# Latent branch: the gate product's second half chunk stands behind the up-projections, which take the score banks

**Trace summary.** How to read it: one execution, slowest core, us unless ns; L and a number is a source line. 1 busy time by engine, 2 the same in 40 slices (tenths; PEclk the granted TensorE clock), 3 DMA queues, 4 the chain that set the end, 5 groups by cost and what they waited for, 6 DMA issues and landing times.

```text
span 1902.5 us, 21391 instructions
## 1 busy us (share of the span) xinstructions
PE 1723.5 (91%) x8338; PEld 1246.2 (66%) x8338; DVE 763.3 (40%) x1501; ACT 544.8 (29%) x943; POOL 503.9 (26%) x282
## 2 busy tenths in 40 slices
PE   7999988799997899999899999679989998899888
PEld 6686675434343786788567886468768685588676
DVE  3443022321213536403564333453585614454453
ACT  1310012000001226412463233332233522443442
POOL 0220000000003432013630343211351434726623
PEclk9999999799999899999999999889999999899999
DMA  8653401899995230013102225502314233033522
GB/s 299 222 199 133 143 35 68 336 405 404 395 412 221 67 133 23 23 59 114 45 1 89 67 89 177 177 24 88 120 45 134 88 101 115 23 122 99 199 78 89
DMA packets 90427, 269.12 MB, mean 141 GB/s; under 512 B 5344, under 2 KB 9696, under 8 KB 83680
## 3 DMA queue, kind: packets, MB, share of 16 engines
q1 hardware_dynamic: 90336, 267.85, 38.4%
HBM read 266.79 MB, written 1.05 MB: 141 GB/s over the span
## 4 chain that ended last, share of the span: by engine, by line
PE 80%; DVE 9%; ACT 3%; POOL 3%; issue 3%; DMA 1%; POOLq 0%; DVEq 0%; SPq 0%; ACTq 0%
PE bank L387 10%; PE bank L389 10%; PE bank L388 10%; PE bank L458 7%; PE bank L446 7%; PE bank L702 6%; PE bank L469 6%; PE bank L849 5%; PE bank L722 3%; PE bank L930 2%; PE bank L932 2%; PE bank L931 2%; PE bank L677 2%; PE bank L818 2%; PE bank L733 1%
## 5 line engine op out<-in xcount | busy, mean ns | idle before, releaser
L387 PE MATMUL bank<-split_ring,h_hi 128*128 128x512 f32 (+2 forms) x896 | 347.0, 387 | 25.3 <-DVE h_lo L1432 10.3
L388 PE MATMUL bank<-split_ring,h_hi 128*128 128x512 f32 (+2 forms) x896 | 344.3, 384 | 0.0
L389 PE MATMUL bank<-split_ring,h_lo 128*128 128x512 f32 (+2 forms) x896 | 343.9, 384 | 0.0
L2203 POOL TENSOR_TENSOR split_ring<-weights_qt_kt,split_ring 128x2048 fp32r<-128x2048 f32 (+2 forms) x38 | 163.6, 4309 | 447.0 <-ACT split_ring L976 445.3
L387 PEld LDWEIGHTS bank<-split_ring,h_hi 128*128 128x128 f32 x896 | 170.8, 191 | 59.4 <-DVE h_lo L1432 11.7
L389 PEld LDWEIGHTS bank<-split_ring,h_lo 128*128 128x128 f32 x896 | 170.8, 191 | 31.7
L388 PEld LDWEIGHTS bank<-split_ring,h_hi 128*128 128x128 f32 x896 | 171.0, 191 | 30.9
L2170 POOL TENSOR_TENSOR small<-small 128x1 f32<-128x1 f32 (+3 forms) x59 | 61.3, 1040 | 449.3 <-DVE small L1385 206.5
L469 PE MATMUL bank<-const,probs 128*128 128x128 f32 x608 | 107.8, 299 | 63.3 <-ACT probs L976 43.2
L469 PEld LDWEIGHTS bank<-const,probs 128*128 128x128 f32 x608 | 71.6, 149 | 131.1 <-ACT probs L976 98.7
L849 PE MATMUL bank<-v,probs 128*128 128x128 f32 x960 | 145.4, 294 | 0.0
(11 more groups left out here) (261 smaller groups left out, 2427.0 us busy)
## 6 DMA issues: line engine op xcount, KB each, us to landing
weights_qt_kt<-in_w_in SPq DMA_DIRECT2D x60, 1024.0 KB, 5.1
weights_qt_kt<-in_w_gate_flat SPq DMA_DIRECT2D x16, 2048.0 KB, 10.5
weights_qt_kt<-in_w_up_flat SPq DMA_DIRECT2D x16, 2048.0 KB, 13.8
weights_qt_kt<-in_w_down_flat SPq DMA_DIRECT2D x16, 2048.0 KB, 13.1
weights_qt_kt<-in_w_ada SPq DMA_DIRECT2D x12, 2048.0 KB, 8.1
weights_qt_kt<-in_w_in SPq DMA_DIRECT2D x7, 2048.0 KB, 9.6
weights_qt_kt<-in_w_br SPq DMA_DIRECT2D x12, 1024.0 KB, 7.5
weights_qt_kt<-in_w_kv SPq DMA_DIRECT2D x4, 2048.0 KB, 8.1
```

The lines of the kernel that those rows point to most:

```text
L387: nc.tensor.matmul(out, h_hi, w_hi[:, c, :], start=(kt == 0), stop=False)
L388: nc.tensor.matmul(out, h_hi, w_lo[:, c, :], start=False, stop=False)
L389: mm = nc.tensor.matmul(out, h_lo, w_hi[:, c, :], start=False, stop=(kt == KT_D - 1))
L2203: g.tensor_tensor(k.split_ring[:, slot, 0:n], k.pool6[:, slot * SLOT:slot * SLOT + n], k.split_ring[:, slot, HALF:HALF + n].bitcast(F32), ...
```

**Old kernel.**

| what | us |
| --- | --- |
| time before, median of 3 | 1899.71 |
| the profiled execution, its time and its span | 1904.93, 1902.5 |
| TensorE busy in the span, mean granted clock | 1723.5 (91%), 0.967 |
| layer 0: gate product, start of its first matmul to start of the latent transposes | 872.95 to 894.76 (96 matmuls) |
| layer 0: first up-projection of queries; of keys and values; end of the last one | 899.74; 916.19; 932.72 |
| layer 1: gate product, start to start of the latent transposes | 1577.16 to 1594.26 (48 matmuls) |
| layer 1: first up-projection of queries; of keys and values; end of the last one | 1597.97; 1605.82; 1621.47 |
| granted clock, layer 0, 932.6 to 939.0 / 939.0 to 943.0 / 943.0 to 947.0 | 1.00 / 0.58 / 1.00 |
| granted clock, layer 1, 1581.0 to 1584.4 / 1587.6 to 1590.7 / 1598.0 to 1602.0 | 1.00 / 0.50 / 1.00 |
| granted clock, layer 1, 1630.4 to 1635.0 / 1635.0 to 1639.5 / 1640.0 to 1644.0 | 0.50 / 0.50 / 0.50 |

**Reference program.**

```python
(na_q, na_k, na_v, cq, ckv, k_rope, dq, dk, dv, z, gm) = jnp.split(h @ w_in_l, split_points, axis=-1)
mq = (rms_norm_2(cq, mla_cq_g) @ w_uq_l).reshape(lead + (MLA_HEADS, MLA_QK))        # 384 -> 8 x 96
kv = (rms_norm_2(ckv, mla_ckv_g) @ w_ukv_l).reshape(lead + (MLA_HEADS, MLA_NOPE + MLA_V))  # 256 -> 1024
k_nope, mv = kv[..., :MLA_NOPE], kv[..., MLA_NOPE:]
mk = rms_norm_2(jnp.concatenate([k_nope, k_r], axis=-1), mla_k_g)
mq = rms_norm_2(mq, mla_q_g)
...
o_mla = blocked_queries(lambda qb: softmax_attend(qb, m_k_all, m_v_all, MLA_SCALE), m_q)
...
y = (jax.nn.sigmoid(g_na) * ((o_na * jax.nn.silu(z_na)) @ w_br_l[0])
     + jax.nn.sigmoid(g_mla) * ((o_mla * jax.nn.silu(z_mla)) @ w_br_l[1])
     + jax.nn.sigmoid(g_diff) * ((o_diff * jax.nn.silu(z_diff)) @ w_br_l[2]))
```

**Change tried.** TensorE does only the first half chunk of the latent branch's gate product where the whole stood; the second half chunk follows behind all up-projections, ahead of the transposes of the key heads, and adds to the same banks. Those banks (G and O) stay held meanwhile, so the up-projections of this branch alternate between the score banks S0 and S1. ScalarE's Silu of the gate product moves behind its copies of the up-projections. VectorE's, GpSimd's and SyncE's programs are the same.

```diff
+    def latent_bank(signal, *key):
+        turn[0] += 1
+        return use("S%d" % (turn[0] % 2), signal, *key)
+
-    def gemm_rows(key, kt, cols, lhs, groups, out_cols=None):
+    def gemm_rows(key, kt, cols, lhs, groups, pick=gemm_bank):
         wt = weights(key, kt, cols)
         for step, tile, c0, n, reader in groups:
-            bank = gemm_bank(*reader)
+            bank = pick(*reader)
...
         for b, branch in enumerate(BRANCHES):
+            def gate_half(part, banks):
+
+                for t in tiles_of(l, "q"):
+                    if part == 0:
+                        banks[t] = k.bank_of["z", l, b, t] = split_bank(k.z_read, l, b, t)
+                    mm = split_tile(("z", l, b), part, 512, t, banks[t], (k.h_hi, k.h_lo))
+                    if part == 1:
+                        mm.then_inc(k.gemm_done.sem, k.gemm_done.step("z", l, b, t))
+                if part == 0:
+                    mm.then_inc(k.gemm_done.sem, k.gemm_done.step("first", "z", l, b))
+
...
                 project("mla", "cq", "q", cols=384)
-                gate_product()
+                z_banks = {}
+                gate_half(0, z_banks)
                 for part, kind, n in (("ckv", "kv", 2), ("cq", "q", 3)):
...
-                               for half in range(2)])
+                               for half in range(2)], pick=latent_bank)
...
-                           for t in late for half in range(2)])
+                           for t in late for half in range(2)], pick=latent_bank)
                 for t in early:
                     keys_values(t)
                 for t in late:
                     turn_heads("mla", "q", t)
                     keys_values(t)
+                gate_half(1, z_banks)
                 for t in early + late:
                     turn_heads("mla", "k", t)
...  (ScalarE)
                 project("mla", "cq", "q", ("z", l, b, "s1"))
-                gate(b)
                 early, late = mla_tiles(l)
...
                 for t in late:
                     turn_heads("mla", "q", t)
                     keys_values(t)
+                gate(b)
                 for t in early + late:
                     turn_heads("mla", "k", t)
```

**Predicted.** The prediction took TensorE to bound the kernel, running dry behind the up-projections. Gains of 4.4 us in layer 0 and nearly 4.4 in layer 1 were summed to about 8.6 us, giving 1891.2 us, range 1885.5 to 1898.

**Effect.** Change in run time: -0.34%.

The changed kernel took 1892.87 us, the median of 20 runs, against 1898.71 us for the kernel before, 20 runs as well. The ratio is 0.9966 with a 95% interval of 0.9953 to 0.998: 6.5 us faster, between 3.8 and 8.9; the two medians themselves lie 5.8 us apart. The runs lie between 1885.5 and 1901.3 us after and between 1896.1 and 1905.0 us before; one run of each, of 3520 and of 2952 us, was disturbed and is left out of these bounds and of the ratio. The profiled execution of after lies near the lower end of its runs, 1887.96 us, and that of before at the upper end, 1904.93 us, so the two spans differ by 17.0 us, more than the change is worth.

The account below looks back on a forecast made before the run.

Parts of the forecast that it names:

- way to faster: Behind the up-projections: half the gate product (10.9 us layer 0, 5.4 layer 1) moves into TensorE's wait for key heads.
- two terms of 4.4 us: Layer 0: first scores at 940.5 instead of 944.88, 4.4 us gained; layer 1: earlier, faster scores, nearly 4.4 us.
- Step 1: Ahead of the up-projections: VectorE's last latent norm limits them; 9.4 and 3.8 us earlier, TensorE idling some 2 and 5.
- Step 2: Layer 0, up-projections to first scores: key heads ready when the half product ends; first scores 4.4 us earlier.
- Step 3: Layer 1, key heads to scores: scores begin some 2.5 us earlier and take 1.9 us less at full clock, nearly 4.4.
- The strongest way to slower: Both layers: low clock from new idle lasts through all query products, adding some 22 us, about 1913 us; slower: 0.04.
- Loads: Next gate's weights: their loads start later, but still ahead of GpSimd's turn for them; no size given.

**Why the prediction was right in sum, and where its steps missed.**

The prediction was 1891.2 us, a gain of some 8.6 us from 1899.71; measured were 1892.87 us against 1898.71, a ratio of 0.9966 (0.9953 to 0.998), which is 6.5 us, or 5.8 between the medians. The way to faster that it named was there. Of its 8.6 us a quarter did not come (its own two terms of 4.4 us add to 8.8), because it counted full clock where the clock is uncertain. That the forecast lies within 2 us of the measured time is partly luck: the median of three that it started from was 1 us above that of twenty, and what one layer gave ranged from 0.3 to 5.5 us between executions.

**The main cause.** In the kernel before, TensorE had nothing to do behind the up-projections until GpSimd had rotated the key heads: it waited 1.15 and 4.05 us in layer 0 and 6.48 and 0.78 us in layer 1. The change puts half of the gate product, work that needs none of this, into that wait. An early start of the up-projections alone is not enough: with the up-projections as early but the half product behind the key heads, the wait of 4.04 us stayed and the kernel took 1900.9 us, ratio 1.0006 (0.999 to 1.0022), against 0.9966 with the wait filled. With the gate product whole and only the score banks taken for the up-projections the ratio was 1.0 (0.9986 to 1.0014), so the banks are only what makes the split possible.

The gain is smaller than the waits that went, since a new wait for the latents stands ahead of the up-projections, 2.17 us in layer 0 and 6.61 in layer 1. From the gate product's start to the first scores TensorE's idle fell from 7.8 to 5.2 us in layer 0, but only from 12.7 to 11.5 us in layer 1 (means of three traces each). So in layer 0 the filled wait is nearly the whole gain of 3.0 us to the first scores. In layer 1 it is 1.2 us, and the rest of that layer's 2.8 us is busy time, which went with the low clock and differs from trace to trace: up to the attention's end its matmuls took 82.0, 86.1 and 88.1 us with the product split, against 87.2 to 87.3 with it whole.

**Step 1, the latents set the new start: right.** The prediction read that VectorE's last norm, not TensorE, would hold the up-projections: they would come 9.4 and 3.8 us earlier. Measured from the start of the gate product they came 8.3 us earlier in layer 0 (18.45 against 26.79 us; 9.2 in a second trace) and 3.0 us in layer 1 (17.81 against 20.81 us). The missing microsecond goes with the lower clock in the transposes ahead: the granted clock was 0.77 over the 7.5 us ahead of the up-projections in layer 0 and 1.00 in the second trace, and in layer 1 four transposes took 1.09 us, 0.60 before the idle. The idle that the prediction put at some 5 us in layer 1 measured 6.61: it took away half of the product at 5.4 us, but in its old place that half had itself waited 2.60 us and then taken 7.2 us, partly at the low clock. What made the latents of layer 1 late, before and after alike, is one norm that ran beside GpSimd's split of a weight chunk: 4.63 us for 128x256, where its neighbours take 0.35. By the Trainium skill, "SBUF — State Buffer", section "SBUF: two separate sides", VectorE and GpSimd share a pair of ports as an exclusive lock: of a GpSimd instruction and a VectorE instruction that runs in a 2-port mode or has two SBUF inputs, the one that starts first has it for the whole instruction and the other is blocked. The trace agrees: GpSimd's 4.55 us instruction began 0.07 us ahead of the norm, and the norm ended 0.15 us behind it.

**Step 2, layer 0 gains 4.4 us to the first scores: right in kind, 3.0 us in size.** The three traces with the split product have the first scores at 68.6, 71.3 and 67.8 us, those without at 71.9, 72.4 and 72.4. The best of them is 4.1 us ahead of the kernel before and close to the prediction. What the term left out is the clock behind the 2.2 us of new idle in front of the up-projections: with the change in layer 0 alone the granted clock was 0.67 over the 7.5 us ahead and the up-projections of queries took 18.3 us, not 15.75.

**Step 3, layer 1 gains 4.4 us: this is the term that was mis-sized, it measured 2.8.** The prediction did count a low clock behind the new idle, for some 3.5 us, at about 1.8 us. It then had the key heads' transposes and the scores at full clock, since TensorE would be busy right up to them, and took 1.9 us for that. TensorE was busy up to about the predicted point (48.1 to 49.7 us behind the gate product's start, predicted 48.3), but the half product of layer 1 is only 5.4 us long, two waits for GpSimd of 1.05 and 1.65 us stayed behind it, and in two of three traces the first scores ran at the low clock just as before: four matmuls in 3.8 us, and 1.98 us in the third. The first scores came 2.0, 1.9 and 0.7 us earlier, where 2.5 was predicted, and the gain of the branch in layer 1 was 5.5, 2.5 and 0.3 us in the three traces. The low stretch ahead was also longer than counted: the 24 matmuls of the queries took 9.76, 9.44 and 11.06 us, against 8.01 before.

**What took part of the gain back was shown in the traces.** With matmuls of no use filling the new idle in both layers, the granted clock stayed at 1.00 ahead of and over the up-projections, in layer 1 they took 8.01 us, and the first scores of layer 1 came at 55.6 us instead of 56.8 and 58.1. Behind that the filler gave nothing: the first scores still ran at the low clock in its trace (3.78 us), and the attention of layer 1 ended at 97.0 us, between the 95.4 and 100.6 us of the two traces without it. That kernel's ratio was 0.9954 (0.9936 to 0.9971) beside 0.9971 (0.9953 to 0.9989) for the change on the same chip; the medians differ by 2.7 us, but the intervals overlap, so that the filler makes the kernel faster is likely and not shown.

**The strongest way to slower did not come, but it was not idle fear.** It was a low clock through all query products, 16 and 8 us of them, for 1913 us. The low clock did come behind the new idle; it lasted over part of these products and cost them at most 2.6 us in layer 0 (18.3 against 15.75) and 3.1 us in layer 1 (11.06 against 8.01), and in all these traces the half product ran at full clock.

**Loads.** The next gate's weights are asked for later, and GpSimd waited for them once, 1.75 us in layer 0, where the prediction had them ahead of its turn. Nothing waited for GpSimd in turn: 62.2 us lie between the first scores and the next gate product in both kernels.

**What to carry to other kernels.**

A product that is accumulated in halves can be cut at the half and its second part put where TensorE waits for another engine; it is worth at most the wait that it fills, less the new wait at its old place, and not the time by which the work ahead of it moves up. When such work is taken away from its old place, look what it hid there: here it hid a chain of norms on VectorE, and the new gap costs, once as idle (2.2 us in one layer; 6.6 us in the other, as much as the old wait) and in most traces again by the clock behind it. Before a profile of one execution is compared with another, count from a point just ahead of the change: here 17 us lay between two spans and 9 of them arose in the two branches that the change touches.

**What the runs showed of the hardware.**

The new idle of 2.2 us in layer 0, with transposes and small waits behind it, was followed by the lower clock in two of three traces: for a short time in one (granted clock 0.77 over the 7.5 us ahead of the up-projections, 1.00 over them) and for some 10 us in the other (0.67 and then 0.83 over 15.8 us). In the third it stayed at 1.00, with the same instructions. The kernel with the half product behind the key heads has the same idle, and there the clock fell too (0.67 and 0.83).

In layer 1 dense matmuls stayed at 1.2 GHz well into the up-projections: TensorE was busy 9.79 of 9.80 us at a granted clock of 0.82 in one execution and of 0.68 in another, of the same kernel. The Trainium skill, "TensorE: Matmul & The Clock Gate", section "What's actually happening", states that the point at which the clock changes varies from run to run for one and the same kernel; these traces agree, with 9.76 and 11.06 us for the same 24 matmuls.

The times spread wider with the change, 1885.5 to 1901.3 us against 1896.1 to 1905.0 before. On the chip where both ran, twelve runs of the change lie between 1889.1 and 1904.0 us and seven with the new idle filled between 1887.8 and 1895.7. That the change has made two more places that depend on the clock would explain it, but this is a reading of eight traces, and was not tried by itself.
